# A decoder layer on eight cores: one parameter load, two sets of V in the opening, output transposes in mid-group, later requests for x tiles, the residual in 16 loads, and the combination of maps in two parts

## Chip, cores and metric

The kernel runs on all 8 cores of one Trainium2 chip. Each core computes one batch element of the layer by itself; nothing passes between cores. The time is that of the slowest core, in microseconds of the device.

## What is computed

One decoder layer with x of 2048 tokens by 2048 features per core, cut to its core:

```python
h = rmsnorm(x, attn_norm_w)
qa, ka, va, qs, ksw, vs = split(h @ w_in)          # 4608 columns
# 8 causal heads with two 64-wide softmax maps, ALiBi; lam from four 64-vectors
a = softmax(q1 k1) - lam * softmax(q2 k2);  oa = rmsnorm(a @ va, subln_w) * (1 - lambda_init)
# 16 query heads, 4 key heads, window of 128, a learned sink in the denominator
ob = softmax([q k over the window, sink])[..., :-1] @ vs
x = x + concat(oa, ob) @ w_out
h = rmsnorm(x, ffn_norm_w)
x = x + (silu(h @ w_gate) * (h @ w_up)) @ w_down   # 5632 wide
return rmsnorm(x, final_norm_w)
```

## The kernel before

Data lie transposed: features on the partitions, tokens along the free dimension, in four token groups `tg` of 512. Weights are read as float32 and cast to bf16 by POOL's DMAs (`load`, L1179) into the ring `wr` of five slots of 2048 columns ("pieces"); a piece is asked for when the last group that reads the piece five places before it is done. Matmuls accumulate in PSUM tile `ps`, eight banks of 512 floats. A "group" (`Dense`) is one accumulation: 16 matmuls of 512 columns for q, k, o (the output projection), g and u, up to 15 for d (the down projection), or 32 matmuls of 256 columns for v. One matmul of 512 columns is L736, one of a v group L730.

The class `Plan` writes one list of steps, and each engine walks through that list and takes the steps that concern it, so its order on every engine is that of the list. The stages:

1. **Opening** (start of `build`, L318). For each `tg`, step `x`: DVE scales the 16 tiles of x into `hT` (L956) and adds up the squares (L949) that ACT makes (L864), all in `prepare` and `square`. PE does the group q of the first unit, each matmul as its `hT` tile appears; then `S` (the sum of squares across partitions, L805), k, `B` (the inverse root spread over partitions, L814), and two v groups of V set 0. Their evictions (DVE for q and k, L974; ACT for v, L879) come after the `x` step of the next `tg`. DVE starts with constants from the parameters and waits for all four parameter loads; ACT makes its constants ahead of its first square.
2. **Attention**, 16 units: diff heads 7 to 2, eight window units, diff heads 1 and 0. Each unit has four jobs (one per token group), each job a list of items: scores (L755), exponentials on ACT (L848), masks on DVE (L1009, L1013), values two items later (L781). Between them `fill` puts the projections of the next unit, as groups that use banks 0 and 1. After a job's last item DVE combines the two maps and makes the squares for the norm of the head (`diff_output`, L1017 to L1044, step `f1`), POOL takes the power, DVE normalises (`normalised`, L1067, step `f2`), and then `obf` is transposed by PE (L796, step `tr`) and copied to `OB` by ACT (L892). In `fill` all transposes that are due stand at the start of a group: they take one bank, and the group begins in the other, in which the group before it has just ended. V sets 1 and 2 of the diff heads are projected in the units before they are needed.
3. **Output projection**, first half (`outproj_a`, two token groups, beside the last job) adds to `X2`, which is loaded by four DMAs of 2 MB (L1254). The second half (`outproj_b`, L409) adds to a ring `XS` of eight tiles of x (L999), each stored to `x2s` in HBM (L1270). After the store of tile n SP asks for tile n + 8 (`second_half_x`, L1235), into the buffer that this store reads, and so first waits for that store to land.
4. **FFN** in two halves of two token groups, each in three thirds of the width; in the second half the results of the first are normalised and stored, and X2 is reloaded from `x2s` by four DMAs.

Of the kernel before, what the change touches and what calls it, by code (L numbers as in the profile page):

```python
# [7 lines left out]
F32 = mybir.dt.float32  # L8
# [23 lines left out]
VSET = {0: 0, 2: 1, 4: 2, 6: 4, 14: 3}  # L32
# [115 lines left out]
class Plan:  # L148


    def __init__(self):
        self.steps = []
        self.groups = []
        self.items = []
        self.jobs = []
        self.pieces = []
        self.piece_last = []
        self.empty = {"q": 0, "k": 0, "v": 0, "x2": 0, "g": 0, "u": 0}
# [15 lines left out]
    def piece(self, *p):  # L174
        self.pieces.append(p)
        self.piece_last.append(-1)
        return len(self.pieces) - 1
# [40 lines left out]
    def release(self, n):  # L218

        for r in self.groups[n].pieces:  # L220
            if r in self.final and self.final[r] == id(self.groups[n]):
                self.step("ld", r + NSLOT)
# [8 lines left out]
    def fill(self, cost):  # L231

        self.owed += cost
        while self.rest and self.owed >= 0.5:
            grp = self.rest[0]
            if self.done == 0:
                while self.transposes:
                    self.step("tr", self.transposes.pop(0), self.bank())
                self.current = self.begin(grp)
            k = min(grp.count - self.done, max(1, int(self.owed / grp.cost + 0.5)))  # L240
            self.step("mm", self.current, self.done, self.done + k)
            self.owed -= k * grp.cost
            self.done += k
            if self.done == grp.count:
# [4 lines left out]
                self.after_group()  # L249

# [9 lines left out]
    def run_jobs(self, jobs, reserve):  # L260
# [12 lines left out]
        for its in lists:  # L273
            for it in its:
# [9 lines left out]
                self.fill(each / 2)  # L284

    def pv(self, i, boundary):
# [3 lines left out]
        if self.items[i].last:  # L290
            j = self.items[i].job
            self.step("f1", j)
            self.due.append([1, j])

    def later(self):
        for d in list(self.due):
            d[0] -= 1
            if d[0] < 0:
# [3 lines left out]
                self.transposes.append(d[1])  # L302

    def drain(self, last_masks=True):
# [4 lines left out]
        for i in range(n - LAG, n):  # L309
            self.fill(3)  # L310
            self.later()
            self.pv(i, 6)
        for _ in range(3):
# [4 lines left out]
    def build(self):  # L318
# [4 lines left out]
        for tg in range(4):  # L323
            self.step("x", tg)
            if tg == 0:
                first = self.projections([0])
                for grp in first:
                    for r in grp.pieces:
                        self.final[r] = id(grp)
                for r in range(NSLOT):  # L330
                    self.step("ld", r)
            else:
                for n in waiting:
                    self.step("ev", n)
            q, k = first[tg], first[4 + tg]
            v = first[8 + 2 * tg:10 + 2 * tg]
            waiting = [self.whole(q, False)]
            self.step("S", tg, self.bank())
            waiting.append(self.whole(k, False))
            self.step("B", tg, self.bank())  # L340
            waiting += [self.whole(x, False) for x in v]
        for n in waiting:
            self.step("ev", n)
# [20 lines left out]

    def outproj_a(self, nu):
# [14 lines left out]
        while self.transposes:  # L380
            self.step("tr", self.transposes.pop(0), self.bank())
# [5 lines left out]
        while self.transposes:  # L387
            self.step("tr", self.transposes.pop(0), self.bank())
# [20 lines left out]
    def outproj_b(self):  # L409
# [6 lines left out]
        for n in range(32):  # L416
# [9 lines left out]
            self.step("xl", n + 8)  # L426
# [3 lines left out]
    def ffn(self, half):  # L430
# [10 lines left out]
        for t, (f0, f1) in enumerate(THIRDS):  # L441
            for f in range(f0, f1):
                for kind in ("g", "u"):
# [4 lines left out]
                    for grp in pair:  # L448
# [45 lines left out]
def build_nc():  # L494
# [15 lines left out]
    nws = din("nws", [128, 48])  # L510
    lams = din("lams", [256])
    subln_w = din("subln_w", [128])
    sinks = din("sinks", [16])
# [34 lines left out]
    wr = at("wr", [128, NSLOT, 2048], BF16, at_d)  # L548

# [17 lines left out]
    sinkbc = const("sinkbc", [128, 16], F32)  # L567
    sinkp = const("sinkp", [128, 16], F32)
    sublnbc = const("sublnbc", [128, 128], F32)
    nw = const("nw", [128, 3, 16], F32)  # L570
    ones = const("ones", [128, 4], F32)
    nh = const("nh", [128, 4], F32)
    lam4 = const("lam4", [128, 4, 64], F32)
# [19 lines left out]
    s_nw = sem("s_nw")  # L593
    s_x = [[sem(f"s_x{i}{q}") for q in range(4)] for i in range(2)]
    s_w = [sem(f"s_w{i}") for i in range(NSLOT)]
    s_xa = [sem(f"s_xa{q}") for q in range(4)]
# [737 lines left out]
```

## Time and profile before

| what | value |
|---|---|
| time, median of 3 runs | 3428.53 us (3111.75 to 3586.67) |
| profiled execution | 3107.51 us, cores from 3095.4 to 3106.3 us |
| span of the profiled core (6) | 3106.3 us |
| PE busy | 2866.7 us, 92% |
| DVE, ACT, POOL busy | 28%, 22%, 8% |
| mean granted TensorE clock | 0.980 on both dies |
| software DMA queue (weights), hardware queue | 36.4% and 7.9% of 16 engines |
| chain that ended last | PE 83%, DVE 6%, DMA 6%, issue 3% |

The profiled execution lies by the fastest of the three runs, and below the median by a tenth. PE is busy almost always, so the time is PE's work plus the stretches in which it stands still, plus what a reduced clock adds. The FFN, from 1263 us on, has hardly a gap; the gaps lie before it. The matmuls of L736 are 87% of PE's busy time (2497.5 of 2866.7 us).

### The profile page before, as it was taken

The page shows a single profiled execution, that of the slowest core. Times are in us where ns is not written, and L with a number is a line of the kernel's source. Part 1 is how long each engine was busy: PE and PEld are TensorE (multiplying, and loading weights), DVE is VectorE, ACT ScalarE, POOL GpSimd, SP SyncE. Part 2 cuts the span into 40 slices and gives each one's busy share as a digit, 9 for nine tenths or more (in the row PEclk, how much of TensorE's full clock was granted, in tenths as well). Part 3 has the DMA queues.
Part 4 walks back from the last instruction along what each step waited for, and adds up shares of the span by engine and source line. Part 5 has one row for each costly group of instructions (what it writes and reads, how often), then busy time and mean ns, then how long its engine had stood idle before and what let it go on. Part 6 is the DMA issues. An engine that isn't in the chain of part 4 may idle for free.

```text
span 3106.3 us, 43155 instructions; the slowest of 8 cores (3095.4 to 3106.3 us)
## 1 busy us (share of the span) xinstructions
PE 2866.7 (92%) x16079; PEld 1404.7 (45%) x16364; DVE 863.1 (28%) x1895; ACT 677.1 (22%) x1205; POOL 238.4 (8%) x419
## 2 busy tenths in 40 slices
PE   3799998988877897899999999999999999999997
PEld 1446464634543443444444444444444444444443
DVE  3542424254333352221211121114221200120025
ACT  2466666544342111100000000012000000000011
POOL 0000000000000010000000000000000000000011
PEclk9899999999998998899999999999999999999998
DMA  7311111111105566564444444445794444444468
GB/s 199 74 23 24 19 25 18 22 28 22 28 15 149 95 134 147 140 136 72 78 77 79 72 77 77 80 70 80 156 211 77 78 76 75 77 78 76 75 108 198
DMA packets 89801, 259.94 MB, mean 84 GB/s; under 512 B 8960, under 2 KB 9216, under 8 KB 89600
## 3 DMA queue, kind: packets, MB, share of 16 engines
q0 software_dynamic: 51264, 181.43, 36.4%
q1 hardware_dynamic: 38336, 75.74, 7.9%
q8 instruction: 138, 2.26, 0.3%
q14 instruction: 63, 0.52, 0.1%
HBM read 413.37 MB, written 25.17 MB: 141 GB/s over the span
## 4 chain that ended last, share of the span: by engine, by line
PE 83%; DVE 6%; DMA 6%; issue 3%; ACT 1%; SPq 1%; DVEq 0%; POOL 0%; ACTq 0%; another core or an unknown queue 0%; POOLq 0%
PE ps L736 72%; DMA x2s<-XS 4%; PE ps L730 4%; PE ps L781 3%; PE ps L755 3%; DVE acc_in L949 1%; ACT pT L848 1%; DVE Q L974 1%; DVE ost L1035 1%; SPq L1245 0%; DMA sublnbc<-subln_w 0%; DMA X<-xT 0%; PE ps L805 0%; DVE obf L1058 0%; DMA wr<-wd 0%
## 5 line engine op out<-in xcount | busy, mean ns | idle before, releaser
L736 PE MATMUL ps<-OB,wr 128*128 128x512 bf16 x6521 | 1442.9, 381 | 24.6 <-DVE XS L999 10.7
L736 PEld LDWEIGHTS ps<-OB,wr 128*128 128x128 bf16 x6656 | 652.0, 98 | 808.0 <-issue 32.6
L736 PE MATMUL ps<-act,wr 128*128 128x512 bf16 x2758 | 606.2, 379 | 3.4 <-DMA wr<-wd 0.4
L736 PE MATMUL ps<-hT,wr 128*128 128x512 bf16 x1572 | 448.4, 396 | 133.6 <-DVE hT L956 62.0
L848 ACT ACTIVATE pT<-ps,bias 128x512 bf16<-128x512 f32 (+3 forms) x662 | 377.7, 629 | 338.7 <-PE ps L755 334.8
L885 ACT ACTIVATE sg<-ps 128x512 f32<-128x512 f32 x176 | 105.0, 597 | 1510.3 <-PE ps L736 1510.3
L736 PEld LDWEIGHTS ps<-act,wr 128*128 128x128 bf16 x2816 | 275.0, 98 | 333.0 <-issue 1.3
L983 DVE TENSOR_TENSOR act<-sg,ps 128x512 bf16<-128x512 f32 x176 | 121.0, 688 | 1045.1 <-PE ps L736 1045.1
L999 DVE TENSOR_TENSOR X<-ps,X 128x512 f32<-128x512 f32 x224 | 154.9, 692 | 516.0 <-PE ps L736 502.6
L736 PEld LDWEIGHTS ps<-hT,wr 128*128 128x128 bf16 x1664 | 148.5, 100 | 296.3 <-issue 196.8
L730 PE MATMUL ps<-wr,hT 128*128 128x256 bf16 x1280 | 161.3, 273 | 4.1 <-DVE K L974 2.5
L781 PE MATMUL ps<-Vd,pT 128*128 128x130 bf16 x1806 | 145.4, 223 | 3.7 <-DVE ost L1035 2.1
L781 PEld LDWEIGHTS ps<-Vd,pT 128*128 128x128 bf16 x1806 | 125.1, 99 | 37.4 <-issue 7.8
L730 PEld LDWEIGHTS ps<-wr,hT 128*128 128x128 bf16 x1280 | 117.4, 98 | 28.2 <-issue 15.2
L755 PE MATMUL ps<-Q,K 64*128 64x128 bf16 (+3 forms) x1198 | 118.1, 274 | 9.7 <-ACT pT L848 5.7
L864 ACT ACTIVATE sqr<-X 128x512 f32<-128x512 f32 x90 | 56.7, 630 | 234.3 <-DVE X L999 234.3
L1185 POOL DMA_DIRECT2D wr<-wd x112 | 59.3, 529 | 584.4 <-PE ps L736 575.8
L755 PEld LDWEIGHTS ps<-Q,K 64*128 64x128 bf16 x1198 | 43.1, 95 | 107.5 <-issue 107.4
L1185 POOL DMA_DIRECT2D wr<-wu x88 | 46.4, 528 | 565.0 <-PE ps L736 565.0
L1185 POOL DMA_DIRECT2D wr<-wg x88 | 46.6, 529 | 551.7 <-PE ps L736 542.7
L949 DVE TENSOR_TENSOR rbc<-rbc,sqr 128x512 f32<-128x512 f32 x120 | 81.8, 682 | 1.4 <-ACT sqr L864 1.4
L1013 DVE TENSOR_TENSOR pT<-pT,maskC 128x256 bf16<-128x256 bf16 x96 | 25.7, 289 | 179.5 <-ACT pT L848 179.5
(81 smaller groups left out, 911.1 us busy)
## 6 DMA issues: line engine op xcount, KB each, us to landing
wr<-wg POOLq DMA_DIRECT2D x88, 512.0 KB, 5.1
wr<-wu POOLq DMA_DIRECT2D x88, 512.0 KB, 5.1
wr<-wd POOLq DMA_DIRECT2D x64, 480.0 KB, 5.0
wr<-wd POOLq DMA_DIRECT2D x48, 448.0 KB, 6.1
stage<-xT SPq DMA_DIRECT2D x16, 1024.0 KB, 16.1
wr<-wo POOLq DMA_DIRECT2D x32, 512.0 KB, 5.9
out<-X SPq DMA_DIRECT2D x64, 256.0 KB, 10.1
wr<-wi POOLq DMA_DIRECT2D x26, 512.0 KB, 6.5
```

Of the source, the lines that this page charges most:

```text
L730: ins = PE.matmul(out=ps[:, grp.bank, j * 256:(j + 1) * 256], lhsT=hT[:, k, t:t + 128], rhs=w[:, k % 8 * 256:(k % 8 + 1) * 256], start=(i ...
L736: ins = PE.matmul(out=ps[:, grp.bank, :], lhsT=w[:, i * 128:(i + 1) * 128], rhs=rhs[:, i, c:c + GT], start=(i == 0), stop=(i == grp.count ...
L755: ins = PE.matmul(out=ps[:, score_bank(i, m), col:col + nq * 128], lhsT=Kb[KBUF[n]][r, kt * 128:(kt + 1) * 128], rhs=Qb[n % 2][r, c:c + nq ...
L781: ins = PE.matmul(out=ps[:, b, c:c + w], lhsT=pT[:, i % 3, m, col:col + 128], rhs=v, start=b not in st["opened"], stop=last_of[it.job, q] ...
L848: ACT.activation(out=pT[:, i % 3, m, col:col + nc_], in_=ps[:, score_bank(i, m), col:col + nc_], func=AF.Exp, scale=0.125, bias=bias[:, b[ ...
L864: ACT.activation(out=dst, in_=src, func=AF.Square).then_inc(s_sq, 1)
L885: ACT.activation(out=sg[:, (grp.seq - 1) % 2, :], in_=ps[:, grp.bank, :], func=AF.Silu).then_inc(s_sil, 1)
L949: DVE.tensor_tensor(out=acc, in0=acc, in1=src, op=ALU.add).then_inc(s_ac, 1)
L974: DVE.tensor_tensor(out=dst[:, grp.tg * GT:(grp.tg + 1) * GT], in0=src, in1=rbc[:, grp.tg, :], op=ALU.mult).then_inc(s_qke, 1)
L983: DVE.tensor_tensor(out=act[:, f, grp.tg % 2 * GT:(grp.tg % 2 + 1) * GT], in0=sg[:, (grp.seq - 1) % 2, :], in1=src, op=ALU.mult).then_inc( ...
L999: DVE.tensor_tensor(out=dst, in0=src, in1=dst, op=ALU.add).then_inc(s_x2, 1)
L1185: POOL.dma_start(out=wr[:, r % NSLOT, 0:n], in_=src).then_inc(s_w[r % NSLOT], 16)
```

## The change

- **Parameters**: one DMA `par` of 128 x 448 floats takes the place of four loads, three of them broadcasts from single rows. DVE waits for it alone; the constants of DVE and ACT are made after the first x tile (`x`, 0, 1).
- **Opening**: V set 1 is projected here too (four v groups per `tg`, not two); its second weight piece has a place of its own, `wx`. A step `x` is in two halves of eight tiles, with the evictions of the `tg` before between them. For `tg` 0, q and k go in turns, tile by tile. x tile 1 is asked for right behind x tile 0.
- **Transposes** stand after 2/4 and 3/4 of a group's matmuls, in the bank of the group before (`other_bank`), and only when an item has passed since they became due.
- **Map combination**: the squares for the head's norm are a step `f1b` of their own, behind the fill that follows `f1`.
- **x tiles** in `outproj_b`: after step n, SP asks for tile n + 5, from n = 3 on.
- **Residual**: X2 comes in 16 loads with 16 semaphores, from x and again from `x2s`.

```diff
-VSET = {0: 0, 2: 1, 4: 2, 6: 4, 14: 3}
+VSET = {4: 2, 6: 4, 14: 3}
...
             if self.done == 0:
-                while self.transposes:
-                    self.step("tr", self.transposes.pop(0), self.bank())
                 self.current = self.begin(grp)
+                self.turned = 0
             k = min(grp.count - self.done, max(1, int(self.owed / grp.cost + 0.5)))
+            ripe = [t for t in self.transposes if t[0] > 0]
+            if ripe and self.turned < 2:
+                at = grp.count * (2 + self.turned) // 4
+                if self.done < at:
+                    k = min(k, at - self.done)
+                else:
+                    self.transposes.remove(ripe[0])
+                    self.step("tr", ripe[0][1], self.other_bank(grp.bank))
+                    self.turned += 1
...
+    def other_bank(self, b):
+        return self.bank() if len(self.banks) > 2 else 1 - b
...
                 self.fill(each / 2)
+                self.rest_of_output()
...
+    def rest_of_output(self):
+        while self.half_done:
+            self.step("f1b", self.half_done.pop(0))
...
+    def opening(self):
+        q, k = self.piece("wi", UNITS[0][1]), self.piece("wi", 8 + UNITS[0][1])
+        v = [[self.piece("wv", a, half) for half in range(2)] for a in range(2)]
+        for r in range(NSLOT + 1):
+            self.step("ld", r)
+        waiting = []
+        for tg in range(4):
+            gq, gk = Dense("q", UNITS[0][1], tg, [q]), Dense("k", 8 + UNITS[0][1], tg, [k])
+            gv = [Dense("v", a, 2 * tg + i, v[a], 2 * a, count=32, cost=0.5) for a in range(2) for i in range(2)]
...
+            self.step("x", tg, 0)
+            for n in waiting:
+                self.step("ev", n)
+            self.step("x", tg, 1)
+            waiting = [self.begin(gq), self.begin(gk)]
+            if tg == 0:
+                for i in range(NK):
+                    for n in waiting:
+                        self.step("mm", n, i, i + 1)
+                self.step("S", tg, self.bank())
+            else:
+                self.step("mm", waiting[0], 0, NK)
+                self.release(waiting[0])
+                self.step("S", tg, self.bank())
+                self.step("mm", waiting[1], 0, NK)
+                self.release(waiting[1])
+            waiting.append(self.whole(gv[0], False))
+            self.step("B", tg, self.bank())
+            waiting += [self.whole(x, False) for x in gv[1:]]
...
-            self.step("xl", n + 8)
+            if n >= 3:
+                self.step("xl", n + 5)
...
-                            if len(fo) % 8 == 0:
-                                self.step("xr", 3 - len(fo) // 8)
+                            if len(fo) % 2 == 0:
+                                self.step("xr", 15 - len(fo) // 2)
...
-        DVE.wait_ge(s_par, 48)
...
-        DVE.wait_ge(s_nw, 16)
+        DVE.wait_ge(s_par, 16)
         for s in steps:
             if s[0] == "x":
-                prepare(s[1])
+                prepare(*s[1:])
+                if s[1:] == (0, 1):
+                    constants()
...
-                for q in range(4):
-                    SP.dma_start(out=X2[:, 4 * q:4 * q + 4, :],
-                                 in_=xT_k[:, 4 * q:4 * q + 4, 0:1024]).then_inc(s_xa[q], 16)
+                for d in range(NK):
+                    SP.dma_start(out=X2[:, d, :], in_=xT[d * 128:(d + 1) * 128, 0:1024]).then_inc(s_xa[d], 16)
```

**PE in the opening.** The rows show `tg` 0 before, on PE; `wr` is the weights, `s_w0` to `s_w4` their loads, `s_hT` the scaled x tiles.

```order
L736 MATMUL ps<-hT,wr 128x512 [waits s_hT] x15
L805 MATMUL ps<-ones,acc_in_60 128x1 [waits s_ac]
L805 MATMUL ps<-ones,acc_in_60 128x1 x3
L736 MATMUL ps<-hT,wr 128x512 [waits s_w1]
L736 MATMUL ps<-hT,wr 128x512 x15
L814 MATMUL ps<-identf,rst 128x128 [waits s_rs]
L814 MATMUL ps<-identf,rst 128x128 x3
L730 MATMUL ps<-wr,hT 128x256 [waits s_w2,s_w3]
L730 MATMUL ps<-wr,hT 128x256 x63
```

In the new program PE has this for `tg` 1, where the parts are in the order of all later token groups (L791 is q and k, L785 is v, L860 is S, L869 is B).

```order
L860 MATMUL ps<-ones,acc_in_61 128x1 [waits s_v,s_ac]
L860 MATMUL ps<-ones,acc_in_61 128x1 x3
L791 MATMUL ps<-hT,wr 128x512 [waits s_qke]
L791 MATMUL ps<-hT,wr 128x512 x15
L785 MATMUL ps<-wr,hT 128x256 [waits s_vev]
L785 MATMUL ps<-wr,hT 128x256 x31
L869 MATMUL ps<-identf,rst 128x128 [waits s_rb,s_rs]
L869 MATMUL ps<-identf,rst 128x128 x3
L785 MATMUL ps<-wr,hT 128x256 [waits s_vev]
L785 MATMUL ps<-wr,hT 128x256 x31
```

The first v group moved ahead of B, two more v groups stand at the end, and every v group now waits for ACT's eviction of the same bank (`s_vev`).

**PE in a window unit.** The same place of a job before: scores, transposes, and the next q group, which waits for DVE's eviction (`s_qke`) of the q group before it.

```order
L755 MATMUL ps<-Q_48,K_50 128x128 [waits s_qke,s_exp]
L755 MATMUL ps<-Q_48,K_50 128x128 x7
L796 MATMUL ps<-ident,obf 128x128 [waits s_oT,s_fr]
L796 MATMUL ps<-ident,obf 128x128 x3
L736 MATMUL ps<-hT,wr 128x512 [waits s_qke]
L736 MATMUL ps<-hT,wr 128x512 x8
L781 MATMUL ps<-Vs,pT 128x66 [waits s_fr,s_vev,s_von,s_msk]
```

And in the new program, on PE (L810 scores, L851 transposes, L836 values):

```order
L810 MATMUL ps<-Q_49,K_50 128x128 [waits s_qke,s_exp]
L810 MATMUL ps<-Q_49,K_50 128x128 x7
L791 MATMUL ps<-hT,wr 128x512 [waits s_oT]
L791 MATMUL ps<-hT,wr 128x512 x7
L851 MATMUL ps<-ident,obf 128x128 [waits s_qke,s_fr]
L851 MATMUL ps<-ident,obf 128x128 x3
L791 MATMUL ps<-hT,wr 128x512
L836 MATMUL ps<-Vs,pT 128x66 [waits s_fr,s_vev,s_von,s_msk]
```

The wait for DVE's eviction moved from the group's first matmul to the transposes eight matmuls later, and the group's first matmul waits for ACT's copy (`s_oT`) of the transposes before.

**SP in the second half of the output projection**, before: the store of a tile, and then the load into the same buffer, which waits for that store (`s_xt0`, `s_xt1`).

```order
L1270 DMA x2s<-XS 128x512 [waits s_x2]
L1240 DMA XS<-xT 128x512 [waits s_xt0,s_sq]
L1270 DMA x2s<-XS 128x512 [waits s_x2]
L1240 DMA XS<-xT 128x512 [waits s_xt1,s_sq]
L1270 DMA x2s<-XS 128x512 [waits s_x2]
```

In the new program SP has four stores first, and each load waits for the store of three tiles earlier (L1336 store, L1310 load).

```order
L1336 DMA x2s<-XS 128x512 [waits s_x2] x4
L1310 DMA XS<-xT 128x512 [waits s_xt0,s_sq]
L1336 DMA x2s<-XS 128x512 [waits s_x2]
L1310 DMA XS<-xT 128x512 [waits s_xt1,s_sq]
L1336 DMA x2s<-XS 128x512 [waits s_x2]
```

What moved is which store a load waits for: the fourth newest, not the newest.

## Rows read from the trace of the kernel before

**Rows 1.** Waits of PE over the span: us in total, times, longest.
```profile
PE ps L736 <- DVE hT L956: 62.0, 35, 45.0
PE ps L736 <- DVE Q L974: 54.2, 34, 4.5
PE ps L736 <- DVE K L974: 10.8, 11, 4.0
PE ps L736 <- DVE XS L999: 10.7, 4, 5.5
PE ps L736 <- DVE X L999: 6.2, 2, 5.5
```

**Rows 2.** Timeline of PE, opening: start us, us, instructions, idle before and releaser.
```profile
45.00 1.44 PE L736 MATMUL ps<-hT,wr 128*128 128x512 bf16 x3 [45.00 <-DVE hT L956]
...
61.86 5.77 PE L736 MATMUL ps<-hT,wr 128*128 128x512 bf16 x16
...
135.41 6.53 PE L736 MATMUL ps<-hT,wr 128*128 128x512 bf16 x16
...
142.68 7.15 PE L730 MATMUL ps<-wr,hT 128*128 128x256 bf16 x64
```

**Rows 3.** Timeline of DVE and ACT, opening.
```profile
38.77 0.23 DVE L1095 TENSOR_TENSOR lam<-lam 128x64 f32<-128x64 f32 x1 [38.77 <-DMA sublnbc<-subln_w]
...
44.37 1.28 DVE L956 TENSOR_SCALAR hT<-stage,nw 128x512 bf16<-128x512 f32 x3 [2.55 <-ACT sinkp L899]
...
120.56 0.48 DVE L956 TENSOR_SCALAR hT<-stage,nw 128x512 bf16<-128x512 f32 x1
...
131.69 0.48 DVE L956 TENSOR_SCALAR hT<-stage,nw 128x512 bf16<-128x512 f32 x1
...
82.72 1.55 ACT L879 ACTIVATE Vd<-ps,rst 128x256 bf16<-128x256 f32 x4
```

**Rows 4.** Line L1232, the four loads of x tile 0.
```profile
L1232 SPq DMA_DIRECT2D stage<-xT x4: 423/504/735, 1.5 to 3.1; - x4
...
DMA to landing us min/median/max: 7.8/25.4/31.1
```

**Rows 5.** Timeline of PE and DVE, last transposes of diff head 1.
```profile
924.38 0.40 PE L796 MATMUL ps<-ident,obf 128*128 128x128 bf16 x4
929.29 3.07 PE L736 MATMUL ps<-hT,wr 128*128 128x512 bf16 x8 [4.51 <-DVE Q L974]
...
928.45 0.69 DVE L974 TENSOR_TENSOR Q<-ps,rbc 128x512 bf16<-128x512 f32 x1
```

**Rows 6.** Windows of 50 us: busy PE, PEld, DVE, ACT, POOL, clock, DMA share, GB/s.
```profile
500.00:550.00 50.00, 45.33 (x326) 22.57 (x331) 20.42 (x63) 28.26 (x50) 4.12 (x5) 0.93 0.07 12
...
900.00:950.00 50.00, 35.16 (x318) 20.21 (x324) 23.58 (x77) 20.59 (x35) 4.03 (x4) 0.83 0.01 1
950.00:1000.00 50.00, 37.63 (x189) 16.58 (x192) 16.38 (x38) 8.83 (x15) 4.73 (x7) 0.90 0.80 213
```

**Rows 7.** Timeline of PE, first groups of the output projection.
```profile
975.36 8.99 PE L736 MATMUL ps<-OB,wr 128*128 128x512 bf16 x27 [5.46 <-DVE X L999]
```

**Rows 8.** Waits of SP's own queue over the span.
```profile
SPq L1238 <- DMA x2s<-XS: 121.2, 24, 7.0
```

**Rows 9.** DMA issues of the page: count, KB each, us to landing.
```profile
XS<-xT SPq DMA_DIRECT2D x32, 256.0 KB, 5.8
x2s<-XS SPq DMA_DIRECT2D x32, 256.0 KB, 5.3
```

**Rows 10.** Timeline of PE, second half of the output projection.
```profile
1116.77 86.50 PE L736 MATMUL ps<-OB,wr 128*128 128x512 bf16 x392
...
1254.93 1.84 PE L805 MATMUL ps<-ones,rbc 128*128 128x1 f32 x8 [23.86 <-DVE rbc L949]
...
1259.57 2.78 PE L736 MATMUL ps<-OB,wr 128*128 128x512 bf16 x9 [0.22 <-issue]
```

**Rows 11.** Window of that stage, columns as in Rows 6.
```profile
1100.00:1150.00 50.00, 49.72 (x244) 24.82 (x248) 28.94 (x47) 9.68 (x16) 5.80 (x9) 1.00 0.71 149
```

More of the change, by code:

```diff
@@ L249, in fill, with all_transposes @@
                 self.after_group()
+    def other_bank(self, b):
+        return self.bank() if len(self.banks) > 2 else 1 - b
+    def all_transposes(self):
+        for t in self.transposes:
+            self.step("tr", t[1], self.bank())
+        self.transposes = []
     def after_group(self):
@@ L322, in build @@
         self.hooks = []
[L323 to L343, printed above, removed]
+        self.half_done = []
+        self.opening()
         self.banks, self.turn = [0, 1], 0
@@ L379, in outproj_a @@
         self.rest = head
-        while self.transposes:
-            self.step("tr", self.transposes.pop(0), self.bank())
+        self.all_transposes()
         self.run_jobs([(nu - 1, 3)], 12)
@@ L386, in outproj_a @@
             self.later()
-        while self.transposes:
-            self.step("tr", self.transposes.pop(0), self.bank())
+        self.all_transposes()
         self.step("xb")
@@ L599, in build_nc @@
     s_rl = [sem(f"s_rl{i}") for i in range(3)]
-    s_st = [sem(f"s_st{q}") for q in range(4)]
+    s_st = [sem(f"s_st{d}") for d in range(NK)]
     s_sl = sem("s_sl")
@@ L703, in inputs @@
         def inputs(n, grp, i):
-            if grp.kind in ("q", "k", "v") and grp.unit == 0 and n % 4 == 0:
+            if grp.kind == "q" and grp.unit == 0:
                 PE.wait_ge(s_hT, grp.tg * 16 + i + 1)
@@ L949, in add_square, with prepare @@
             DVE.tensor_tensor(out=acc, in0=acc, in1=src, op=ALU.add).then_inc(s_ac, 1)
-        def prepare(tg):
-            for k in range(NK):
+        def prepare(tg, half):
+            for k in range(8 * half, 8 * half + 8):
                 if k % 4 == 0:
@@ L961, in prepare @@
                     add_square(tg, k - 1)
[L962 removed]
+            if half:
+                add_square(tg, NK - 1)
         def empty(n):
@@ L1123, in dve_program @@
+        DVE.wait_ge(s_par, 16)
         for s in steps:
             if s[0] == "x":
-                prepare(s[1])
+                prepare(*s[1:])
+                if s[1:] == (0, 1):
+                    constants()
             elif s[0] == "ev":
@@ L1181, in load @@
                 return
-            if r >= NSLOT:
-                POOL.wait_ge(s_dg, plan.piece_last[r - NSLOT] + 1)
+            if r > NSLOT:
+                POOL.wait_ge(s_dg, plan.piece_last[before[r]] + 1)
             src, n = source(*pieces[r])
-            POOL.dma_start(out=wr[:, r % NSLOT, 0:n], in_=src).then_inc(s_w[r % NSLOT], 16)
-        for r in range(NSLOT):
+            POOL.dma_start(out=slot(r)[:, 0:n], in_=src).then_inc(s_w[plan.slot[r]], 16)
+        before = {plan.follower(r): r for r in range(len(pieces))}
+        for r in range(NSLOT + 1):
             load(r)
@@ L1316 @@
     norms = [f(attn_norm_w)[0], f(ffn_norm_w)[0], f(final_norm_w)]
+    small = [f(a)[0] for a in (sinks, subln_w, lambda_q1, lambda_k1, lambda_q2, lambda_k2)]
     shared = {
```

159 lines of the change are left out of this document (90 added, 69 removed).

## Prediction, written before the changed kernel ran

> **What bounds the kernel now.** I read the mean clocks of the cores first (all eight are alike), then the waits of PE, the timelines of PE around its long waits, what DVE, ACT and SP do there, and windows for clock and DMA. PE is busy 92% of the span, so only three things can give time: its waits, its half-speed stretches, and PE work that lies in one of its waits. The waits have four places. In the opening PE waits 62.0 us for `hT`, 45.0 of them before its first matmul [rows 1]. In attention it waits 54.2 + 10.8 = 65.0 us for DVE's evictions of Q and K, in 45 pieces [rows 1]. At the residual it waits 6.2 us, in the second half of the output projection 10.7 us for `XS` [rows 1], and then once for 23.86 us [rows 10]. What follows is reckoned against the profiled execution, 3107.5 us, which is 1.2 us above its span. The median shown, 3428.5, is a tenth higher, and the lowest of the three runs 3111.8; I forecast for an execution like the profiled one.
>
> **Opening, what goes.** DVE's first instruction is at 38.77, released by the last parameter load, and its first `hT` at 44.37, behind constants that end with ACT's sink constants [rows 3]. PE starts at 45.00 [rows 2]. But x tile 0 had landed before: four loads issued up to 3.1, the last of which took 31.1, so 34.2, the first 7.8 [rows 4]. In the new order the first matmul can run at about 15, and the loads set the pace. By 34.2 some 4.2 MB of x and 2.6 MB of weights had come in, 0.21 MB per us; the sixth weight piece and the larger parameter load are 0.7 MB more, so the last quarter lands at about 37.7. With three more tiles at (131.69 - 120.56)/11 = 1.01 us each [rows 3] the last `hT` of tg 0 starts at T0 = 41.
>
> **Opening, what comes.** V set 1 is 8 groups of 32 matmuls, and 64 cost 7.15 [rows 2]: 28.6 us that leave the attention and enter here. Before, PE stood still for much of each tg, so I follow the chain. Counted from the start of the last `hT` of a tg: S ends at +3.7 (131.69 to 135.41), k takes 5.8 to 6.5 at a partly reduced clock and 3.5 at full speed (16 x 0.22), I take 5.3; v0 3.6, B 0.9 and three v groups 10.7 bring PE to +24.2. ACT copies B at +14.2, squares half a tile (8.1), evicts four v groups (0.39 per half group [rows 3], 3.3 in all, the last after PE's end), and reaches +25.9; the second half of the tile puts the next last `hT` 6.3 later. So a tg takes 32.2 us, with ACT and DVE in the ring, where it took 24.4. For tg 0, k is done with q, but DVE's constants (38.77 to 44.37, 5.6 [rows 3]) now lie between the last square and S's result: B at +9, the next `hT` end at +28.4. The opening ends at 41 + 28.4 + 2 x 32.2 + 24.2 = 158, where it ended at 142.68 + 7.15 = 149.8. So 8 us of the 28.6 are given back: **-20**. Bounds: full clock in k and T0 = 38 give -30; T0 = 46 and a tg of 34 us give -12. Unit 1 without its V groups has the make-up of unit 0, which has none either, so I see no new bound there.
>
> **Transposes and map combination.** The row pair is typical: transposes at 924.38, then 4.51 us until DVE evicts Q at 928.45, behind the whole map combination [rows 5]. 59 groups of the timeline start behind transposes in this way. In the new order the next group starts in the bank of the transposes, which ACT had copied half a group ago, and the eviction is asked for only eight matmuls (1.8 us) and the scores further on; the mean of the 45 waits is 65.0/45 = 1.4 us. The split combination lets the eviction pass the squares. So the 65.0 goes, and the clock with it: 0.93 and 0.83 in two windows [rows 6] are (0.07 + 0.17) x 50 = 12 us lost. What comes back: the first values of a job wait for the combination itself, hidden so far by that stall, and some transposes still wait; no row shows it, between 0 and 1 us for each of the 59. I take 8 in all, since most of the 59 wait less than the slack just named. **-69**; bounds -77 and -18.
>
> **Residual.** PE waits 6.2 us for X2 [rows 1], and 27 matmuls after it take 8.99 instead of 5.9 [rows 7]. The first 512 KB take some 6 us (256 KB take 5.8 [rows 9]) where the first 2 MB arrive after 15 at issue 959; the first sum is due at 966. **-9**; bound 0 if the small loads come too late. The reload of X2 in the FFN now makes SP wait for 16 pairs of stores; at 5 to 10 us each that is under 170 us, and the tiles are due after 60 groups of 3.5 us, 211. It costs nothing.
>
> **x tiles.** SP waits 24 times, 121.2 us in all, for a store to land before it may ask for the next tile [rows 8]: about 5.1 us of wait, the issues, and so a pace of 6.2 us per tile where PE needs 16 x 0.22 = 3.5 (86.50/392 = 0.22 [rows 10]). The reserve of eight tiles hides that at first (392 matmuls in 86.5 us, full speed [rows 10]), then PE stands. After the 392 come 80 matmuls and S, 18.5 us at full speed; they should end at 1221.8 and end at 1259.57 + 2.78 = 1262.35 [rows 10]: 40.5 us, of which 10.7 and 23.86 are waits and 6 clock. In the new order the store waited for is three tiles old, and the load has 5 x 3.5 = 17.6 us where it takes 5.8 [rows 9]. **-40**, if DMA keeps up. The window at 1100 moved 149 GB/s at a share of 0.71, that at 950 213 GB/s at 0.80 [rows 6, 11]. Full pace needs 0.79 MB per 3.52 us, 223 GB/s, so a share of 0.84 by the one row and 1.06 by the other. At 1.06 a group takes 3.7 us and 6 us come back. I take the row of 213 GB/s, whose rate is the nearest.
>
> The Trainium skill, DMA: Bandwidth & Descriptors, section Bandwidth, speaks against the smaller and denser loads: "Batch DMAs to ≥1 MiB for ≥75% of peak", with 138 GB/s for 64 KB and 341 for 1 MB. An estimate from it of some 220 GB/s for pieces of 256 to 512 KB, against the 298 GB/s that this stage would read and write in HBM (weights as float32), makes 4.8 us per group, and the term would be near 0 in place of -40. No row shows the stage at that pace yet.
>
> **Sum.** 3107.5 - 20 - 69 - 9 - 40 = 2969.5, so 2970 us, 4.4% less.
>
> **Rivals.**
> - *DMA binds the output projection.* For it: the share of 1.06 above. Against it: 213 GB/s at 0.80. If stores and loads, slower for their density, set the pace of 6.2 us again, the whole term is lost: 3010. By the page's rule above it would come out so too.
> - *The waits move to ACT's copy.* A group now starts with a wait for `s_oT`, and ACT has up to 28.26 us of 50 to do [rows 6]. At 1 us for each of 59: 2970 + 59 - 8 = 3021. Against it: half a group lies between.
> - *V set 1 is not hidden.* If the ring of ACT and DVE grows by the full 28.6, the opening gives nothing: 2990.
> - *Slower: every mid-group transpose waits for DVE.* It stands in front of half a group, scores and values. In [rows 5] the eviction ends 4.8 us after the transposes begin. At that wait, 59 x 4.8 = 283, less the 8 already counted: 3245, slower by 4.4%. It passes the old time at (138 + 8)/59 = 2.5 us each. Against it: eight matmuls and scores come first, and the eviction no longer stands behind the squares.
>
> **Chances.** The likeliest case has 0.68, DMA 0.11, ACT's copy 0.10, V set 1 not hidden 0.08, the slower case 0.02, and 0.01 is left. The likeliest case's own range comes from its bounds taken partly together: 2936 to 2995. For 8 in 10 I reach from 2935 to 3025, over the first three rivals. A measurement of this kernel can tell about 2% from no change, 62 us, so 3045 is the border: 0.95 faster; all costs at their worst bound, -12, -18, 0, 0, give 3078, so within 2% has 0.03, and slower 0.02.
>
> **What would show it.** Opening: DVE's first `hT` before 20 us, first scores at about 158; a V end near 180 would refute the ring. Attention: no wait over 1 us behind L851, the waits of L791 for Q under 5 us; waits of L851 on obf or of L791 on OB would be the rivals. Residual: no wait on X. Output projection: SP without waits for x2s, the wait of 23.86 gone, a group every 3.5 us, DMA share 0.84 in the stage. The mean clock should rise from 0.980 to about 0.985. The FFN must stay as it is; a change there would make the forecast wrong by something I have not seen.

## The result and the profile after

| what | before | after |
|---|---|---|
| median of the runs | 3270.14 us (3111.21 to 3586.67, 4 runs) | 3169.81 us (2963.54 to 3521.45, 4 runs) |
| profiled execution | 3107.51 us | 2964.21 us |
| PE busy | 2866.7 us, 92% | 2866.8 us, 97% |
| mean granted clock, profiled core | 0.980 | 0.989 |

The ratio after to before is 0.9526, 95% interval 0.9485 to 0.9567; the forecast, 2970 against 3107.5, was 0.9557. The row of before has one run more than the table ahead of the prediction. In two of the four runs after, one die stood at a granted clock of 0.81 to 0.86 and ended by 3374 and 3520 us, the other die by 2964 us as both dies did in the rest, so the median of 3169.8 lies halfway between, and what follows goes by the runs at 2964.

The head of the page after; the third line is the chain of work that ended last:

```profile
span 2962.8 us, 43492 instructions; the slowest of 8 cores (2958.2 to 2962.8 us)
...
PE 2866.8 (97%) x16364; PEld 1396.3 (47%) x16364; DVE 863.0 (29%) x1895; ACT 678.7 (23%) x1205; POOL 239.2 (8%) x419
...
PE 93%; DVE 3%; DMA 2%; issue 1%; ACT 1%; POOL 0%; DVEq 0%; SPq 0%; ACTq 0%; POOLq 0%
```

PE's busy sums are equal to 0.1 us, but only by chance: both traces hold 16364 weight loads of PE, and that of before lacks 285 of the 16364 matmuls that the trace after has. What went is idle time, and half-speed time too, as the clock shows: 0.020 x 3106 - 0.011 x 2963 gives some 30 us, an estimate from the mean clocks. The waits of PE after (us in total, times, longest), which answer to [rows 1]:

```profile
PE ps L791 <- DVE hT L1015: 35.3, 23, 13.4
PE ps L851 <- DVE obf L1129: 13.7, 10, 6.4
PE ps L836 <- DVE ost L1095: 5.2, 5, 1.9
...
PE ps L791 <- DMA wr<-wi: 3.9, 1, 3.9
...
PE ps L791 <- ACT OB L947: 2.1, 5, 0.6
...
PE ps L851 <- DVE Q L1034: 0.3, 1, 0.3
```

The two waits of the projections for Q and K, 65.0 us, are gone, and so are the rows for X and XS. The opening's wait for `hT` is 35.3 where it was 62.0. The timeline of PE in the opening, which answers to [rows 2]:

```profile
13.36 0.58 PE L791 MATMUL ps<-hT,wr 128*128 128x512 bf16 x1 [13.36 <-DVE hT L1015]
17.88 3.14 PE L791 MATMUL ps<-hT,wr 128*128 128x512 bf16 x7 [3.94 <-DMA wr<-wi]
28.39 4.01 PE L791 MATMUL ps<-hT,wr 128*128 128x512 bf16 x8 [7.36 <-DVE hT L1015]
...
49.31 1.13 PE L869 MATMUL ps<-identf,rst 128*128 128x128 f32 x8 [1.11 <-POOL rst L1282]
...
71.92 6.54 PE L791 MATMUL ps<-hT,wr 128*128 128x512 bf16 x16
...
155.97 0.39 PE L810 MATMUL ps<-Q,K 64*128 64x512 bf16 x2
```

And DVE's first, ninth and last `hT` of token group 0, which answer to [rows 3]:

```profile
12.23 1.28 DVE L1015 TENSOR_SCALAR hT<-stage,par 128x512 bf16<-128x512 f32 x3 [12.23 <-DMA stage<-xT]
...
34.65 0.49 DVE L1015 TENSOR_SCALAR hT<-stage,par 128x512 bf16<-128x512 f32 x1 [2.81 <-DMA stage<-xT]
...
41.64 0.48 DVE L1015 TENSOR_SCALAR hT<-stage,par 128x512 bf16<-128x512 f32 x1
```

PE starts 31.6 us earlier, at 13.36 for 45.00, but then it goes at the pace of the x tiles, whose last is scaled at 41.64. DVE's longest waits for x end at 27.76 and 34.65, and from there on it takes a tile each 1.0 us without waiting. The opening ends with the first scores at 155.97, where they stood at 149.76, and holds 28.6 us of V groups more.

A pair of diff head 1 that answers to [rows 5]: behind the transposes the group goes on at once.

```profile
843.56 0.38 PE L851 MATMUL ps<-ident,obf 128*128 128x128 bf16 x4 [1.27 <-DVE obf L1129]
843.78 0.59 PE L791 MATMUL ps<-hT,wr 128*128 128x512 bf16 x2
```

PE in the output projection, which answers to [rows 7] and [rows 10]:

```profile
864.11 7.72 PE L791 MATMUL ps<-OB,wr 128*128 128x512 bf16 x30 [0.30 <-ACT OB L947]
...
911.62 0.38 PE L851 MATMUL ps<-ident,obf 128*128 128x128 bf16 x4 [1.69 <-DVE obf L1129]
918.43 0.58 PE L851 MATMUL ps<-ident,obf 128*128 128x128 bf16 x4 [6.42 <-DVE obf L1129]
...
1011.29 100.31 PE L791 MATMUL ps<-OB,wr 128*128 128x512 bf16 x464
...
1115.70 0.95 PE L860 MATMUL ps<-ones,rbc 128*128 128x1 f32 x8
```

The 392 matmuls after which PE stood still are now 464 in one piece. The windows of 50 us, which answer to [rows 6] and [rows 11] (busy PE, PEld, DVE, ACT, POOL, then clock, DMA share, GB/s):

```profile
500.00:550.00 50.00, 50.00 (x418) 31.10 (x417) 19.76 (x61) 26.75 (x55) 3.23 (x4) 1.00 0.13 22
...
1000.00:1050.00 50.00, 50.00 (x246) 24.34 (x244) 31.36 (x49) 9.69 (x16) 4.26 (x8) 1.00 0.85 186
1050.00:1100.00 50.00, 50.00 (x234) 22.65 (x233) 25.52 (x40) 9.46 (x15) 4.23 (x8) 1.00 1.00 226
```

The waits of SP's queue, which answer to [rows 8], and the time to landing in the stretch from 985 to 1110 us, which answers to [rows 9]:

```profile
SPq L1353 <- DMA out<-X: 124.7, 16, 12.3
...
SPq L1308 <- DMA x2s<-XS: 25.1, 10, 4.4
```

```profile
x2s<-XS SPq DMA_DIRECT2D x32, 256.0 KB, 9.8
wr<-wo POOLq DMA_DIRECT2D x12, 512.0 KB, 9.1
XS<-xT SPq DMA_DIRECT2D x24, 256.0 KB, 11.2
```

SP waits 25.1 us for stores in place of 121.2. But landing takes about twice as long as the page of before had it, and the DMA share is 1.00 in the second window.

The stages, each from the start of one row to the start of the next in the timelines of the two profiled cores (the third ends with the first matmul behind the last B):

| stage | before | after | difference |
|---|---|---|---|
| start to first scores | 149.76 | 155.97 | +6.2 |
| to the first matmul on `OB` | 812.6 | 708.1 | -104.5 |
| to the last B of the projection's first part | 154.4 | 147.2 | -7.2 |
| to the start of the last column sums of its second part | 145.4 | 104.4 | -41.0 |
| FFN and end | 1844.1 | 1847.1 | +3.0 |

The V groups, 28.6 us, moved from the second row into the first; so the opening gives 22.4 and attention 75.9.

### The profile page after: what moved, and what is told of

The parts are those of the page before. It is cut to its first block, busy times and chain, and to the rows that moved or that the text cites. A ratio compares the mean times of both kernels' runs of the same rounds, so it can differ in the third digit from the quotient of the medians.

```text
span 2962.8 us, 43492 instructions; the slowest of 8 cores (2958.2 to 2962.8 us)
## 1 busy us (share of the span) xinstructions
PE 2866.8 (97%) x16364; PEld 1396.3 (47%) x16364; DVE 863.0 (29%) x1895; ACT 678.7 (23%) x1205; POOL 239.2 (8%) x419
## 3 DMA queue, kind: packets, MB, share of 16 engines
q0 software_dynamic: 51264, 181.43, 37.7%
## 4 chain that ended last, share of the span: by engine, by line
PE 93%; DVE 3%; DMA 2%; issue 1%; ACT 1%; POOL 0%; DVEq 0%; SPq 0%; ACTq 0%; POOLq 0%
PE ps L791 80%; PE ps L785 5%; PE ps L836 4%; PE ps L810 3%; DMA stage<-xT 1%; DVE acc_in L1008 1%; PE ps L851 1%; DMA wr<-wd 0%; PE ps L860 0%; PE ps L869 0%; ACT pT L903 0%; DVE ost L1095 0%; DVE obf L1129 0%; DVE X L1153 0%; POOL rq L1287 0%
## 5 line engine op out<-in xcount | busy, mean ns | idle before, releaser
L791 PE MATMUL ps<-OB,wr 128*128 128x512 bf16 x6656 | 1444.3, 380 | 0.3 <-ACT OB L947 0.3
L791 PEld LDWEIGHTS ps<-OB,wr 128*128 128x128 bf16 x6656 | 651.9, 98 | 784.6 <-issue 5.6
L791 PE MATMUL ps<-act,wr 128*128 128x512 bf16 x2816 | 609.7, 379 | 1.9 <-DMA wr<-wd 1.8
L791 PE MATMUL ps<-hT,wr 128*128 128x512 bf16 x1664 | 473.6, 390 | 41.1 <-DVE hT L1015 35.3
L791 PEld LDWEIGHTS ps<-act,wr 128*128 128x128 bf16 x2816 | 275.3, 98 | 334.6 <-issue 3.8
L791 PEld LDWEIGHTS ps<-hT,wr 128*128 128x128 bf16 x1664 | 146.8, 99 | 203.8 <-issue 104.3
L836 PE MATMUL ps<-Vd,pT 128*128 128x130 bf16 x1806 | 142.3, 220 | 5.2 <-DVE ost L1095 5.2
L785 PE MATMUL ps<-wr,hT 128*128 128x256 bf16 x1152 | 144.3, 273 | 1.0 <-ACT OB L947 1.0
L836 PEld LDWEIGHTS ps<-Vd,pT 128*128 128x128 bf16 x1806 | 122.1, 98 | 40.3 <-issue 9.5
L810 PE MATMUL ps<-Q,K 64*128 64x128 bf16 (+3 forms) x1198 | 116.9, 271 | 7.2 <-ACT pT L903 4.3
L785 PEld LDWEIGHTS ps<-wr,hT 128*128 128x128 bf16 x1152 | 107.1, 98 | 21.3 <-issue 8.4
L810 PEld LDWEIGHTS ps<-Q,K 64*128 64x128 bf16 x1198 | 42.7, 94 | 105.7 <-issue 105.7
```

The source lines that it names most:

```text
L785: ins = PE.matmul(out=ps[:, grp.bank, j * 256:(j + 1) * 256], lhsT=hT[:, k, t:t + 128], rhs=w[:, k % 8 * 256:(k % 8 + 1) * 256], start=(i ...
L791: ins = PE.matmul(out=ps[:, grp.bank, :], lhsT=w[:, i * 128:(i + 1) * 128], rhs=rhs[:, i, c:c + GT], start=(i == 0), stop=(i == grp.count ...
L810: ins = PE.matmul(out=ps[:, score_bank(i, m), col:col + nq * 128], lhsT=Kb[KBUF[n]][r, kt * 128:(kt + 1) * 128], rhs=Qb[n % 2][r, c:c + nq ...
L836: ins = PE.matmul(out=ps[:, b, c:c + w], lhsT=pT[:, i % 3, m, col:col + 128], rhs=v, start=b not in st["opened"], stop=last_of[it.job, q] ...
```

## Experiments

Ratios are to the kernel before, measured side by side, with the 95% interval.

### x tiles alone, and the x tiles undone

`b_xl5` is the kernel before with the new request rule only:

```diff
-            self.step("xl", n + 8)
+            if n >= 3:
+                self.step("xl", n + 5)
```

> The kernel before, with only the later requests for x tiles (tile n + 5 after step n). Theory 1, the chain of stores: SP's 24 waits for x2s go, PE no longer waits for XS nor 23.86 us for the squares, and the time falls by 40 to 42 us, to about 3066, in the second half of the output projection alone. Rival, the DMA engines bind this stage: their share goes to 1.00 and PE still waits for XS, and less than 30 us are gained, 3077 or more.

Measured 3069.3 us, ratio 0.9891 (0.9807 to 0.9975), so a gain that is small but clear of the interval: 38.2 us less than 3107.5. The wait of PE ahead of the last column sums, 23.86 us before, and that of SP for the stores:

```profile
PE ps L806 <- DVE rbc L950: 2.6, 1, 2.6
...
SPq L1239 <- DMA x2s<-XS: 24.2, 10, 3.8
```

`a_xl8` is the changed kernel with the old rule again, the same two lines the other way.

> The changed kernel with the old request rule for x tiles (after step n ask for n + 8, so behind the store just issued). Theory 1: the term is the same in the new surroundings: SP waits about 120 us in 24 pieces for the stores again, the 23.9 us wait of PE ahead of the last column sums returns with some 11 us of waits for XS, and the time is 2964 + 41 = 3005 (3001 to 3008). Rival: the earlier stages of the changed kernel leave the weights' ring and the buffers in another state, so that part of the delay is hidden: 2985 to 2998. Rival that says nothing was won by the rule itself but by the calmer surroundings: 2964 to 2970.

Measured 3003.7 and 3006.2 us, ratio 0.9713 (0.9511 to 0.9914): 39.5 us more than the changed kernel's 2964.2. The wait of the last column sums, and SP's for the stores, are back:

```profile
PE ps L859 <- DVE rbc L1007: 31.4, 2, 28.8
...
PE ps L790 <- DVE XS L1058: 8.6, 4, 3.7
```

```profile
SPq L1307 <- DMA x2s<-XS: 124.9, 24, 8.3
```

The term is 38 to 40 us, alone or among the other edits, and the request rule is its cause. The rivals of both expectations, a gain under 30 us and a gain by calmer surroundings, are refuted.

### Transposes alone, and the combination in one part

`b_tr` is the kernel before with the transposes in mid-group and nothing else, so with the map combination still in one part:

```diff
-                while self.transposes:
-                    self.step("tr", self.transposes.pop(0), self.bank())
                 self.current = self.begin(grp)
+                self.turned = 0
...
+            ripe = [t for t in self.transposes if t[0] > 0]
+            if ripe and self.turned < 2:
+                at = grp.count * (2 + self.turned) // 4
+                if self.done < at:
+                    k = min(k, at - self.done)
+                else:
+                    self.transposes.remove(ripe[0])
+                    self.step("tr", ripe[0][1], self.other_bank(grp.bank))
+                    self.turned += 1
```

> The kernel before, with only the transposes in mid-group, in the bank of the group before; the combination of the maps stays in one part. Theory 1, the bank: the 65 us of waits of L736 for DVE's Q and K and the clock behind them go by this alone, -68 to -76 us, about 3035. Rival, the eviction's place on DVE: as long as Q and K stand behind the whole combination, the transposes (which now wait for them) or the next group still wait, and the gain is 40 us or less, 3067 or more.

Measured 3032.9 us in one execution, 74.6 less than 3107.5, and 3052.1 in the profiled one; ratio 0.977 (0.9687 to 0.9852). The size of the term rests on the one execution and on core 4 of the profiled one, with a mean clock of 0.986: there attention takes 733.6 us, from 149.21 to 882.77, for 812.6 before, 79 less. The projections (L752 here) have no wait for Q or K left; the transposes wait 0.3 us for Q and the scores 1.7 us for K:

```profile
PE ps L771 <- DVE K L990: 1.7, 1, 1.7
...
PE ps L812 <- DVE Q L990: 0.3, 1, 0.3
```

`a_nosplit` is the changed kernel with `f1b` right behind `f1`:

```diff
             self.step("f1", j)
-            self.half_done.append(j)
+            self.step("f1b", j)
```

> The changed kernel with the map combination in one part again (the squares right behind the combination, before the fill). Theory 1: the bank carries the gain, so this costs 0 to 6 us, about 2967. Rival, the eviction's place on DVE carries it: PE waits again at L851 for Q and K, in the diff units above all, and 25 us or more are lost, 2989 or more.

Measured 2964.0 to 2964.8 us, ratio 0.9519 (0.9466 to 0.9571), against 2963.5 and 2964.2 with the split. So the transposes' place gives the whole term, and the split gives nothing that these runs can tell. I had named both as a cause.

### One V set in the opening

`a_oneset` leaves V set 1 to the attention, in unit 1, with five slots as before:

```diff
-VSET = {4: 2, 6: 4, 14: 3}
+VSET = {2: 1, 4: 2, 6: 4, 14: 3}
...
-        v = [[self.piece("wv", a, half) for half in range(2)] for a in range(2)]
+        v = [[self.piece("wv", a, half) for half in range(2)] for a in range(1)]
```

> The changed kernel with V set 1 back in unit 1 and one V set in the opening. Theory 1: V set 1 fills part of PE's waits in the opening. Without it the opening ends about 12 us earlier (one token group takes about 30.5 us, as ACT's squares and evictions set it, and the last V groups are 7 us shorter), and unit 1 is 28.6 us longer: +16 us, about 2980. Rival, V set 1 lengthens the opening by its full time: the opening gets 28.6 us shorter and the total stays within 3 us of 2964.

Measured 2974.1 us, ratio 0.9551 (0.9498 to 0.9604): 9.9 more. The first scores:

```profile
141.33 0.39 PE L810 MATMUL ps<-Q,K 64*128 64x512 bf16 x2
```

The opening ends 14.6 us earlier than with two sets, so half of the 28.6 us of V is hidden there. Against before it ends 8.4 earlier: the early start of PE by 31.6 us comes to no more, since the x tiles set the pace. The expectation of +16 was too high: attention is longer by 27.2 (735.3 for 708.1), which would give 12.6, and some two microseconds came back behind it, as much as cores of one run differ.

### Residual in 4 loads

```diff
-                for d in range(NK):
-                    SP.dma_start(out=X2[:, d, :], in_=xT[d * 128:(d + 1) * 128, 0:1024]).then_inc(s_xa[d], 16)
+                for q in range(4):
+                    SP.dma_start(out=X2[:, 4 * q:4 * q + 4, :],
+                                 in_=xT_k[:, 4 * q:4 * q + 4, 0:1024]).then_inc(s_xa[4 * q], 16)
```

(DVE's wait for the loads goes with it, to one semaphore for four tiles.)

> The changed kernel with its first residual in 4 loads of 2 MB again, as before the change (the reload for the FFN stays at 16). Theory 1: the wait for X returns, since the first sum is due some 7 us after the loads are asked for and the first 2 MB took some 15 us to arrive before; PE waits 5 to 6 us and the output projection's first part takes 154 us in place of 147.2. Time +6 to +9 against the changed kernel's 2964, so 2971 (2969 to 2974). Rival: the three microseconds that the first part kept in obf waits hide the load in part, or the loads now start earlier against the first sum; then no wait on X shows and the time stays at 2964 (2962 to 2966).

Measured 2972.4 and 2972.6 us in two executions, 8.3 more than 2964.2, and 3003.1 in the profiled one; ratio 0.9591 (0.9455 to 0.9726), an interval too wide for a term of this size, so 8.3 is not settled by it. The mechanism shows on core 5 of the profiled one, with a mean clock of 0.986:

```profile
862.91 7.84 PE L791 MATMUL ps<-OB,wr 128*128 128x512 bf16 x30 [0.27 <-ACT OB L947]
...
877.78 8.49 PE L791 MATMUL ps<-OB,wr 128*128 128x512 bf16 x28 [6.15 <-DVE X L1059]
```

The wait of [rows 1], 6.2 us, is back, and 28 matmuls behind it take 8.49 where the 30 of the next row but one take 6.65 at full speed.

### Is DMA at its edge in the output projection?

`a_xl7` asks for tile n + 7 after store n, so the store waited for is the one before the newest. `a_store2` stores each tile twice, the first time into a buffer that nothing reads.

```diff
-            if n >= 3:
-                self.step("xl", n + 5)
+            if n >= 1:
+                self.step("xl", n + 7)
```

> The changed kernel, but tile n + 7 is asked for after step n, from n = 1 on, so that each request waits for the store of the tile before (one store behind, where the changed kernel is three behind and the kernel before none). Theory 1, the chain of stores: SP issues store n + 1 only when store n - 1 has landed, so the pace is half a landing time. With the 5.3 us of the kernel before that is 2.7 us and nothing is lost, 2964; with the 9.8 us that stores take in the changed kernel it is 4.9 us, some 1.4 us more for each of about 24 tiles, less the reserve of eight tiles: 5 to 20 us more, 2969 to 2984. I expect between, about 2970. Rival, DMA rate alone counts: the bytes are the same, and nothing changes, 2964.

```diff
+                    SP.dma_start(out=x2t[j], in_=XS[:, j % 8, :]).then_inc(s_xt[j % 8], 16)
                     SP.dma_start(out=x2s[j], in_=XS[:, j % 8, :]).then_inc(s_xt[j % 8], 16)
```

> The changed kernel, each tile of the second half of the output projection stored twice (once more to a scratch tensor in HBM). The DMA share was 1.00 in 1050 to 1100 us at 226 GB/s, and PE did not wait. Theory 1, the engines are at their edge there and only the reserve of eight tiles hides it: 1.05 MB per group at 226 GB/s is 4.6 us, 32 groups lose 35 us, of which the reserve hides up to 15: +20 to +35 us, 2984 to 2999. Rival, a share of 1.00 is no limit yet, since packets only take longer: +0 to +10 us, 2964 to 2974.

`a_xl7` took 2962.8 us, ratio 0.9558 (0.9506 to 0.9611), no loss where I expected 6 us. SP waits 58.8 us for stores in 18 pieces, and the traffic in the window below is somewhat thinner than the 226 GB/s of the changed kernel: stores land in 7.1 us, x tiles in 6.8, for 9.8 and 11.2. So one store of distance is enough here; three are not needed. The windows of `a_xl7`, and then of `a_store2`:

```profile
1050.00:1100.00 50.00, 50.00 (x233) 22.71 (x232) 25.41 (x40) 9.45 (x15) 4.10 (x8) 1.00 0.97 215
```

```profile
1050.00:1100.00 50.00, 49.79 (x229) 22.64 (x232) 24.13 (x38) 5.67 (x9) 3.69 (x7) 1.00 1.02 233
1100.00:1150.00 50.00, 30.93 (x139) 13.49 (x140) 17.74 (x28) 7.82 (x13) 2.64 (x5) 0.91 1.01 257
```

`a_store2` took 2983.2 to 2987.0 us in three executions, 19 to 23 more, and 3003.2 in the profiled one; ratio 0.9616 (0.9584 to 0.9649). The wait ahead of the last column sums is back:

```profile
PE ps L861 <- DVE rbc L1009: 18.1, 2, 15.6
```

The store adds 0.26 MB to the 0.79 MB of a group, a third. With it the engines give 233 to 257 GB/s at a share of 1.01 to 1.02, and PE falls behind. So the changed kernel, at 226 GB/s and 1.00, has no room for this denser stream, but it needs none. The share alone is no measure of the rate: near 1.0 it stands beside 226, 233 and 257 GB/s. And `a_store2` changes two things at once, the bytes and the number of stores that a load must wait for; which of them costs the 20 us is not separated.

### What is left at the edges of the stages

`a_late` makes the last two sets of transposes, whose waits of 1.69 and 6.42 us stand in the timeline above, six groups of the second part later:

```diff
-        self.all_transposes()
         self.step("xb")
         self.banks = list(range(8))
-        self.rest = tail
+        last, self.transposes = self.transposes, []
+        self.rest = tail[:6]
+        self.flush()
+        self.transposes = last
+        self.all_transposes()
+        self.rest = tail[6:]
```

> The changed kernel, with the last two sets of transposes six groups later, behind groups of the output projection that do not read them, in place of right behind the last values. Theory 1: PE's waits of 1.69 and 6.42 us for obf (the combination, its squares, POOL's power and DVE's product, one after the other) are pure latency, and six groups of 3.5 us cover them: -8 us, and 2 to 4 us of clock, about 2953. Rival, the wait moves to the loads or to DVE's sums behind it: no change, 2964.

Measured 2957.1 us, ratio 0.9537 (0.9488 to 0.9586): 7.1 less, where 11 were expected. Both waits went (8.1 us), but a new one of 4.2 us, of a projection group for `ost`, stands in their place:

```profile
PE ps L855 <- DVE obf L1133: 5.5, 8, 2.0
...
PE ps L795 <- DVE ost L1099: 4.2, 1, 4.2
```

`a_best` adds to this that ACT evicts the v groups of the `tg` before after the second half of the x step, not between the halves:

```diff
             self.step("x", tg, 0)
-            for n in waiting:
+            for n in waiting[:2]:
                 self.step("ev", n)
             self.step("x", tg, 1)
+            for n in waiting[2:]:
+                self.step("ev", n)
```

> As a_late, and in the opening ACT evicts the V groups of a token group after the squares of the second half of the next x tile, not between its halves. Theory 1, ACT's place in the ring sets the pace of the opening: its four evictions (3.1 us) and its wait of 2.1 us for PE's last V group go out of the ring, DVE's part stays, and each of three token groups gets 3 to 4 us shorter: -10 us more, about 2943. Rival, DVE or PE sets the pace: less than 3 us more than a_late.

```profile
149.64 0.39 PE L816 MATMUL ps<-Q,K 64*128 64x512 bf16 x2
```

The first scores come at 149.64, 6.3 earlier, and the time is 2951.1 us (2950.5 to 2952.1 in three executions), ratio 0.9502 (0.948 to 0.9524). It beats both kernels: 13 us under the changed one. ACT's evictions did bind the opening, but by 2 us per `tg`, where I had reckoned 3 to 4 for this edit.

## Why the prediction was right and wrong

**The step that failed** is the first, "I forecast for an execution like the profiled one". It puts at nothing, without a reason, what a reduced clock on a die adds to the median, although the median shown before lay 321 us above the profiled execution. The runs showed 205.6 us for this term after the change (3169.8 against 2964.2) and 162.6 us before (3270.1 against 3107.5). So the median after lies outside 2935 to 3025, while the profiled execution, 2964.2, is inside, 5.8 under the forecast. Why some runs have the reduced clock stays open, and how many of four do is chance. The sum of the four edits, and the ratio of 0.9526 for 0.9557, came near the forecast. The low end of the likeliest case, 2936, comes from no term: all the best bounds together give 3107.5 - 30 - 77 - 9 - 40 = 2951.5.

**Opening**: -22.4 for -20. The last `hT` of the four token groups start at 41.64, 68.20, 100.60 and 132.17 us, so 26.6 us and then 32.4 and 31.6, where I had T0 = 41, 28.4 and 32.2; the first scores come at 156.0 (forecast 158). B of the first group comes 7.7 us behind T0 (forecast 9), which gives most of the two microseconds. T0 itself came out right in part by luck: I had the last quarter of x tile 0 land at 37.7 with three more tiles behind it, but it was the third quarter that DVE waited for last, until 34.65, and then it took seven more tiles at 1.0 us. k took 6.54, 5.70 and 5.28 us, where I had taken 5.3. `a_oneset` and `a_best` show the ring at work, and that the V groups are half hidden.

**Transposes**: -75.9 for -69; `b_tr` gives -75 to -79 by itself. The 65.0 us for Q and K are 0.3. Of the 8 us that I let come back, 6.0 came: waits for `ost` rose from 2.1 to 5.2 and those for the copy `OB` from 0 to 2.8, while the waits of transposes for `obf` were in the trace before already (13.6 us, and 13.7 after). What the sum had at nothing, and what makes the term larger, are other waits of attention, of which 9.0 us went too: those for the exponentials (`pT`), 8.5 before and 4.3 after, and those of projections and V groups behind evictions of K and V, 4.8 before and none after. The largest, before and then after:

```profile
PE ps L755 <- ACT pT L848: 5.7, 20, 0.9
...
PE ps L730 <- DVE K L974: 2.5, 4, 0.9
```

```profile
PE ps L810 <- ACT pT L903: 4.3, 16, 0.9
```

These waits come to 67.6 us less, which leaves some 8 of the 75.9 for the clock, where I had 12. The clock went up as said, to 1.00 at 500 to 550 us. The part of the argument that gave the split combination a share in it fell with `a_nosplit`. Neither rival appeared: the waits for ACT's copy are 3.1 us in all, not 59, and those of the transposes for DVE's eviction 0.3, where the slower rival needed 2.5 us in each of 59 places.

**Residual**: -7.2 in the stage, 8.3 by `a_res4`, for -9. The wait on X is gone. The new waits of SP in the FFN (124.7 us in 16 pieces) left no wait of PE for X. The two `obf` waits of this stage stayed; I had not listed them, and `a_late` won 7 us by moving them.

**x tiles**: -41.0 in the stage and 38 to 40 by the two experiments, for -40. The size was right, one assumption in it was not: I took the row of 213 GB/s for the nearest and so a share of 0.84 at full pace. It was 0.85 in one window and 1.00 in the other, near the other bound, 1.06. PE lost nothing, and the reserve of eight tiles tells why. From the store of a tile to the use of the next one in its buffer there are eight groups, 8 x 3.46 = 27.7 us. In the changed kernel a store takes 9.8 us to land and a load 11.2, 21.0 together; in `a_store2` the second store takes 14.8 and the load 15.4, 30.2 together, and 20 of the 40 us are lost. This bound is a rough estimate from medians: on core 0 of `a_store2` the two are 14.1 and 13.6, 27.7 together, and PE still waits 14.39 us ahead of the last column sums. The kernel before had only 11.1, but there SP held the next store back until the last had landed, and the pace was set by that.

The Trainium skill, DMA: Bandwidth & Descriptors, section Bandwidth, had led to an estimate of 4.8 us per group and a term near 0 for pieces of 256 to 512 KB. The trace disagrees: 464 matmuls in 100.31 us are 3.46 us per group, at 226 GB/s landed, or an estimated 300 GB/s with the weights counted as float32, against the 220 of the estimate. The measurement decides; the rival that I built on this page did not come. The step from 4.8 us to a term near 0 was also wrong in itself, since the pace before was 6.2 us: at 4.8 half of the loss per group, 1.4 of 2.7 us, would have been won.

**FFN**: +3.0, where nothing should have changed. Over the eight cores, the stage takes 1842.8 to 1845.0 us before and 1844.4 to 1847.1 after, with medians of 1843.6 and 1846.0, so about two of the three may be real. The waits for `wr<-wd` are 1.8 us where they were 0.4. The 16 reloads do not explain it: `a_xl8` has them too, and its median is 1843.9. What the faster stage ahead leaves to the FFN stays open.

## What to carry to other kernels

Before a PE instruction is placed, ask which bank or buffer it takes and when the last reader of that buffer was issued: moving the transposes from the start of a group to its middle was worth 76 us, and a distance of three stores between a load and the store that it must wait for was worth 40; a distance of one gave the same. A start 30 us earlier is worth only what the next limit leaves, here 8, unless work that was waiting elsewhere is put into the gaps. And where the figure asked for is a median over runs that scatter by a tenth, forecast the ratio and say what the median is made of.

## What the hardware did that I had not expected

**A reduced clock that is the same for 100 us, with PE busy all the while.** In the profiled execution of `b_tr`, core 2 was granted 0.81 in two whole windows, with PE busy for 48.8 and 50.0 us of 50, where core 4 had 1.00 with the same program:

```profile
150.00:200.00 50.00, 48.81 (x337) 24.51 (x335) 16.69 (x54) 30.59 (x58) 3.65 (x5) 0.81 0.21 37
200.00:250.00 50.00, 50.00 (x327) 23.61 (x328) 21.50 (x65) 27.64 (x49) 4.26 (x5) 0.81 0.07 12
```

The line of the projections on core 2, and then on core 4, from 160 to 250 us (duration in ns, shortest, median, longest):

```profile
L752 PE MATMUL ps<-hT,wr x186: 434/437/438, 159.7 to 249.6; 128*128 128x512 bf16 x186
```

```profile
L752 PE MATMUL ps<-hT,wr x227: 378/379/391, 159.6 to 249.6; 128*128 128x512 bf16 x114
```

All 186 take 434 to 438 ns, so 0.81 is no mixture of matmuls at 1.2 and at 2.4 GHz: single ones in the opening, at the lower level, took 580 to 590 ns (the first row of its timeline above), and here each is slower than at full speed by the same 58 ns. `a_res4` shows it too, on its core 2, 0.81 in the windows from 150 to 300 us, where its core 5 had 1.00. It isn't the reduced clock of [rows 6], which stands beside gaps of PE, 35.16 us busy of 50 at 0.83. What sets it no run here shows.

**Landing time is not a cost by itself.** With the engines at a share of 0.85 and then 1.00, stores of 256 KB took 9.8 us to land instead of 5.3 [rows 9] and loads 11.2 instead of 5.8, and no wait of PE came of it. Before the change SP waited for each store before it went on, 121.2 us in all; with one store of distance (`a_xl7`) or three the waits of PE are gone, and they are back only in `a_store2`, where store and load together take longer than eight groups.
